# Four layers on one core: the level steps of HGRN2 and 20 low halves move from GpSimd to VectorE

### What does this kernel compute?

```python
bcum = jnp.cumsum(lc, axis=3)          # running sum of log forget gates
pair = jnp.exp(jnp.minimum(bcum[..., :, None, :] - bcum[..., None, :, :], 0.0))
att = jnp.einsum('bhnik,bhnjk,bhnijk->bhnij', qc, kc, pair)
att = jnp.where(causal, att, 0.0)
o_intra = jnp.einsum('bhnij,bhnjv->bhniv', att, vc)
```

### Which lines change?

VectorE makes GpSimd's three steps of each level, right after its own product of that level, and all the low halves. The order in which the items are walked and the places of the buffers are the same; the counts of the semaphores too, except that the first addition counts on VectorE's own step semaphore. GpSimd keeps its fills and its DMA issues.

```diff
-POOL_UNITS = [*range(6, 24, 3), *range(95, 136, 3)]
+POOL_UNITS = []
...
         w.wait_ge(s.hg_up, 8 * g + it.stage + 1)
         dve.tensor_tensor(up(work, size), up(work, size), up(Q[:, :], size), ALU.mult).then_inc(s.hg_q, 1)
+        w.wait_ge(s.hg_kin, g + 1)
+        w.wait_ge(s.hg_down, 8 * g + it.stage + 1)
+        dve.tensor_tensor(down(work, size), down(work, size), down(K[:, :], size), ALU.mult).then_inc(s.hg_k, 1)
+        if it.stage < len(LEVELS):
+            shape = [P, HPC * SEQ // (2 * size), size]
+            end_up = up(F[:, :], size)[:, :, size - 1:size].to_broadcast(shape)
+            end_down = down(F[:, :], size)[:, :, size - 1:size].to_broadcast(shape)
+            dve.tensor_tensor(down(S[:, :], size), down(S[:, :], size), end_up, ALU.add).then_inc(s.dve_step, own.one())
+            w.wait_ge(s.dve_step, own.n)
+            dve.tensor_tensor(up(F[:, :], size), up(F[:, :], size), end_down, ALU.add).then_inc(s.hg_fix, 1)
...
-        elif kind == "hg_exp":
-            size = (LEVELS + [P])[it.stage]
-            work = [m.work_a, m.work_b][it.stage % 2][:, 0:HPC * SEQ]
-            w.wait_ge(s.hg_kin, it.group + 1)
-            w.wait_ge(s.hg_down, 8 * it.group + it.stage + 1)
-            pool.tensor_tensor(down(work, size), down(work, size), down(K[:, :], size), ALU.mult).then_inc(s.hg_k, 1)
...
-                pool.tensor_tensor(down(S[:, :], size), down(S[:, :], size), end_up, ALU.add).then_inc(s.pool_step, own.one())
-                w.wait_ge(s.pool_step, own.n)
-                pool.tensor_tensor(up(F[:, :], size), up(F[:, :], size), end_down, ALU.add).then_inc(s.hg_fix, 1)
```

### Where does the old version spend its time?

The page is one execution under the profiler, slowest core; times in us unless marked ns, Lnnn a source line. Parts: engine busy times, 40 slices in busy tenths (PEclk is TensorE's granted clock), DMA queues, the critical chain, the costliest instruction groups (busy, mean ns, idle before and its releaser), DMA issues.

```text
span 2663.3 us, 38495 instructions
## 1 busy us (share of the span) xinstructions
PE 2571.1 (97%) x16085; PEld 2318.7 (87%) x16085; DVE 1610.9 (60%) x1954; ACT 1261.4 (47%) x1586; POOL 134.3 (5%) x92
## 2 busy tenths in 40 slices
PE   7799999999999998999999999999999989999997
PEld 7778777799998887999999999999988889999886
DVE  4676775466756774666555664565565566666655
ACT  5545755446555643444444443444444444444543
POOL 1220232200000000000000000000000000000000
PEclk9899999999999998999999999999999999999999
DMA  6443444567757784788567666757764547666653
GB/s 197 142 127 119 137 125 135 182 208 244 245 197 244 249 277 141 239 261 259 182 198 256 219 209 209 231 180 229 239 196 157 191 142 240 220 216 218 208 194 131
DMA packets 250463, 532.04 MB, mean 200 GB/s; under 512 B 16440, under 2 KB 18816, under 8 KB 250160
## 3 DMA queue, kind: packets, MB, share of 16 engines
q1 hardware_dynamic: 249232, 526.58, 61.4%
q0 software_dynamic: 896, 2.94, 0.3%
q10 hardware_dynamic: 160, 0.05, 0.0%
HBM read 527.41 MB, written 2.10 MB: 199 GB/s over the span
## 4 chain that ended last, share of the span: by engine, by line
PE 93%; DVE 3%; ACT 2%; issue 1%; DMA 0%; ACTq 0%; DVEq 0%
PE proj L794 15%; PE proj L796 15%; PE proj L795 15%; PE proj L802 13%; PE proj L803 13%; PE proj L804 13%; PE att L842 2%; PE att L825 2%; PE att L929 1%; PE att L885 1%; PE att L947 1%; PE att L975 1%; DVE w_lo L1376 1%; PE att L817 1%; PE att L938 1%
## 5 line engine op out<-in xcount | busy, mean ns | idle before, releaser
L1376 DVE TENSOR_TENSOR w_lo<-raw,w_hi 128x1024 fp32r<-128x1024 f32 (+1 forms) x788 | 972.4, 1236 | 729.4 <-ACT w_hi L1051 727.0
L1051 ACT ACTIVATE w_hi<-raw 128x1024 fp32r<-128x1024 f32 x808 | 845.9, 1052 | 804.5 <-PE proj L796 428.0
L802 PE MATMUL proj<-h_hi,w_hi 128*128 128x256 f32 x2816 | 812.3, 288 | 3.1 <-issue 2.0
L804 PE MATMUL proj<-h_hi,w_lo 128*128 128x256 f32 x2816 | 798.6, 284 | 0.0
L803 PE MATMUL proj<-h_lo,w_hi 128*128 128x256 f32 x2816 | 798.4, 284 | 0.0
L794 PE MATMUL proj<-w_hi,h_hi 128*128 128x512 f32 (+1 forms) x1824 | 733.2, 402 | 4.9 <-POOL w_lo L1534 4.5
L796 PE MATMUL proj<-w_hi,h_lo 128*128 128x512 f32 (+1 forms) x1824 | 713.1, 391 | 0.0
L795 PE MATMUL proj<-w_lo,h_hi 128*128 128x512 f32 (+1 forms) x1824 | 712.2, 390 | 0.0
L802 PEld LDWEIGHTS proj<-h_hi,w_hi 128*128 128x128 f32 x2816 | 542.1, 193 | 7.6 <-issue 4.6
L803 PEld LDWEIGHTS proj<-h_lo,w_hi 128*128 128x128 f32 x2816 | 542.1, 193 | 1.1
L804 PEld LDWEIGHTS proj<-h_hi,w_lo 128*128 128x128 f32 x2816 | 541.5, 192 | 0.0
(11 more groups left out here) (197 smaller groups left out, 1466.1 us busy)
## 6 DMA issues: line engine op xcount, KB each, us to landing
raw<-in_a_w_in SPq DMA_DIRECT2D x320, 512.0 KB, 4.5
raw<-in_mod_w SPq DMA_DIRECT2D x192, 512.0 KB, 4.3
raw<-in_w_in_odd SPq DMA_DIRECT2D x128, 512.0 KB, 4.2
raw<-in_b_w_in SPq DMA_DIRECT2D x128, 512.0 KB, 3.7
raw<-in_w_in_even SPq DMA_DIRECT2D x96, 512.0 KB, 3.6
raw<-in_w_out_even SPq DMA_DIRECT2D x32, 512.0 KB, 3.9
raw<-in_w_out_odd SPq DMA_DIRECT2D x32, 512.0 KB, 6.0
raw<-in_a_w_out SPq DMA_DIRECT2D x32, 512.0 KB, 3.9
```

Source lines behind the costliest of these rows:

```text
L802: pe.matmul(o, hi[:, kk, ws], x_hi[:, xk], start=start and b % 2 == 0, stop=False)
L804: done = pe.matmul(o, lo[:, kk, ws], x_hi[:, xk], start=False, stop=stop and b % 2 == 1)
L1051: act.activation(m.w_hi[u.n % SPLIT_N][:, 0:size], m.raw[i][:, 0:size], ACT.Copy).then_inc(s.hi_ready, 1)
L1376: dve.tensor_tensor(m.w_lo[ring][:, 0:size], m.raw[i][:, 0:size], m.w_hi[ring][:, 0:size].bitcast(F32), ALU.subtract).then_inc(s.lo_dve, 1)
```

### What were the times without the change?

| | value |
|---|---|
| median of 3 runs | 2662.38 us |
| profiled execution, its time | 2665.14 us |
| profiled execution, its span | 2663.3 us |
| PE busy | 2571.1 us (97%) |
| VectorE (DVE) busy | 1610.9 us (60%), 1954 instructions |
| ScalarE (ACT) busy | 1261.4 us (47%) |
| GpSimd (POOL) busy | 134.3 us (5%), 92 instructions |
| share of PE in the chain that ended last | 93% |
| DVE w_lo L1376, all 788 | 972.4 us busy, 1236 ns each |

### Faster or slower?

New time over old: 0.997, so close to no change.

The changed kernel took 2654.82 us (median of 7 runs, 2651.91 to 2659.18) against 2662.38 us before (7 runs, 2659.12 to 2666.48). The ratio is 0.997, with a 95% interval of 0.9959 to 0.9982: 7.56 us less by the medians, 4.8 to 10.9 us by the interval.

The account below looks back on a forecast made before the run. The matrix engine (PE) was taken to bound the kernel, busy for 97% of the span, with only its gaps before 560 us to win or lose. Sum: 2662.4 - 6 - 1.2 - 2 + 2, about 2655 us, range 2644 to 2664.

Parts of the forecast that it names:

- The wait for the first level: PE's 8.8 us wait: upper product 6.7 us earlier, lower product 0.7 us later, gain about 6 us.
- VectorE's load: VectorE's queue: 54 us of work added, 30 to 35 us back from unstretched instructions, net some 20 us more.
- The wait for a low half: PE's 4.5 us wait for a low half made by GpSimd: shrinks by 1.2 us on VectorE.
- The smaller waits: PE's smaller waits in the second group: perhaps 1 to 3 us gained; VectorE's longer queue gives back about 2.
- The way to the other side: At 16 levels, waiting in VectorE's queue costs PE about 0.5 us each, giving 2670 us; chance of slower 0.09.

### Why was the prediction right, and where it was not?

**Main cause.** The change took 7.56 us off by the medians (2662.38 to 2654.82 us). In the kernel before, GpSimd's level steps (for each level of the recurrence a lower product and two additions) held off VectorE's instructions that read two SBUF tensors, and one such stretch lay on PE's path. Rotation instructions of 128x64 and 128x128 (the norm and rotation of queries and keys) stood ahead of the first level's upper product, for which PE waited 8.8 us. Meanwhile GpSimd made the lower products and the additions of the first two levels. With those six GpSimd instructions alone moved to VectorE, the same rotation instructions took 0.22 us instead of up to 1.56 us, the product started 6.6 us earlier, PE waited 2.8 us, and the first layer ended 6.0 us earlier, of 10.0 us with the whole change. (Both are counted in the traces from the same low half at about 100 us; the timed gain was 0.12%, interval 0.02 to 0.21%, of 0.30%.) With everything but those six moved, PE waited 8.8 us again, the layer ended 3.3 us earlier, and the kernel took 0.9996 of the time before (0.9986 to 1.0005). And with additions that nobody waits for put back on GpSimd in the changed kernel it took 2682.65 us, 0.85% over the kernel before (0.70 to 1.00%), while fills in their place left it at 2649.22 us, 0.30% under it.

**The wait for the first level.** Forecast: the six stretched rotation instructions go back to their own length, the product comes 6.7 us earlier, PE then needs the lower product 0.7 us later, a gain of about 6 us. Measured: 6.65 us earlier, the lower product 0.60 us behind, the wait 8.8 to 2.8 us. This step held, term by term.

**VectorE's load.** Forecast: 54 us of work moved to VectorE, 30 to 35 us given back because its own instructions are no longer stretched, a net of some 20 us. Measured: busy 12.9 us more, so about 54 - 13 = 41 us came back. The mechanism was right and the term too small. The largest parts were the low halves (1332 to 1221 ns each up to 560 us, some 13 us), the rotation work (about 11 us) and the upper products (about 1000 to 680 ns, 5 us).

**The wait for a low half.** Forecast: PE's wait of 4.5 us for a low half (w_lo) made by GpSimd shrinks by 2.40 - 1.23 = 1.2 us, because VectorE makes a low half in half the time. It failed: the wait became 5.2 us. The two times were also those of another shape: the low half that PE waits for has 128x512, and it took 1.78 us on GpSimd. The timeline of the kernel before shows why the wait grew, and below it that of the changed kernel:

```profile
82.80 1.22 DVE L1308 SCALAR_TENSOR_TENSOR slot<-slot 128x1024 f32<-128x1024 f32 x1 [4.99 <-ACT slot L993]
83.36 1.78 POOL L1534 TENSOR_TENSOR w_lo<-raw,w_hi 128x512 fp32r<-128x512 f32 x1 [9.76 <-ACT w_hi L1051]
...
84.06 2.17 DVE L1311 SCALAR_TENSOR_TENSOR slot<-slot 128x1024 f32<-128x1024 f32 x1
```

```profile
85.28 1.22 DVE L1308 SCALAR_TENSOR_TENSOR slot<-slot 128x1024 f32<-128x1024 f32 x1 [4.99 <-ACT slot L993]
...
86.54 1.22 DVE L1311 SCALAR_TENSOR_TENSOR slot<-slot 128x1024 f32<-128x1024 f32 x1
...
87.69 1.28 DVE L1386 TENSOR_TENSOR w_lo<-raw,w_hi 128x512 fp32r<-128x512 f32 x2
88.42 0.58 PE L794 MATMUL proj<-w_hi,h_hi 128*128 128x256 f32 x1 [5.25 <-DVE w_lo L1386]
```

GpSimd, with a queue of its own, put the low half in between L1308 and L1311 (and L1311 paid, 2.17 us where it takes 1.22 in the changed kernel), and PE went on at 85.20 us, 2.40 us after the start of L1308. On VectorE the low half stands behind both, and PE goes on at 88.42 us, 3.14 us after the start of L1308. The forecast went by the length of one instruction; what decided was its turn in VectorE's queue.

**The smaller waits.** Forecast: 1 to 3 us in the second group of heads, and 2 us given back by VectorE's longer queue. Measured: 3.1 us between the first and fifth product of the first group (45.37 us before, 42.23 us after, and 42.26 us in the kernel that moved all but the first two levels), and only 0.8 us from the second group's first product to the end of the layer (220.73 and 219.93 us). Between the two stretches 0.6 us were lost. The place was wrong, and so in part was the kind. A second stretch of rotation work is no longer held off there, and with all but the first two levels moved PE was idle for 5.3 us between those products instead of 6.6. But in the changed kernel it was idle for 5.9 us there, only 0.7 less. The other 2.5 us are busy time, 36.33 us where it was 38.80, at a granted clock of 0.96 where it was 0.90. The forecast had no term for the clock. What VectorE's queue gave back is small: 0.7 us at the low half above, and at most the 0.6 us between the stretches.

**The way to the other side.** The rival was that each level would wait its turn in VectorE's queue, ScalarE would stand before each next exponential, since GpSimd had run ahead of VectorE, and PE would lose 0.5 us at each of 16 levels. It did not happen. The second product of the first group starts 5.70 us after the first in the changed kernel (109.83 to 115.53) where it was 3.77 us, so VectorE does pace the levels there. But PE's waits on the mask step fell from 5.8 to 4.4 us, and its idle time from about 100 us to the end of the first layer fell from 34.7 to 26.9 us.

**The total.** The four terms, -6 - 1.2 - 2 + 2, gave 2655 us; the time was 2654.82 us. In the traces the first term was -6.0, the low half +0.7, and everything behind the first level -4.0, of which 1.9 us are less waiting and 2.1 us PE's busy time at the higher clock, where the forecast had -2 + 2. The closeness is partly luck: one term had the wrong sign (-1.2 for +0.7), two that cancelled stood for -4.0, and the forecast gain of 7.2 us stands beside 10.0 us in the traces after 100 us and 7.6 us by the medians, with executions of one kernel 7 us apart.

The Trainium skill, in "SBUF — State Buffer", section "SBUF: two separate sides", states that GpSimd and VectorE share one pair of ports under "an exclusive lock, not a bandwidth split", which a VectorE instruction with two SBUF inputs takes only against a GpSimd instruction that reads SBUF. The traces agree: rotation instructions of 0.22 us took up to 1.56 us beside an addition or product of GpSimd and stayed at 0.22 us beside a fill, and an instruction with a PSUM input kept 0.74 us beside additions.

### What carries over to other kernels?

GpSimd's elementwise work on SBUF was not free parallel work here. Look at VectorE's instructions of one shape that read two SBUF tensors: if they take longer than their shortest time while GpSimd is busy, GpSimd's time is charged to VectorE too. What it costs is decided by where it falls: here one stretch, ahead of a product that PE waited for, carried most of the gain. Fills on GpSimd did no harm here; moving work to an in-order queue costs a little where it then stands behind something long (0.7 us here).

### What was not expected of the hardware?

Granted clock of PE by windows, first the kernel before, then the one with idle fills (us, PE busy, granted clock, DMA share, GB/s):

```profile
750.00:800.00 50.00, 50.00 (x357) 0.93 0.56 183
```

```profile
750.00:800.00 50.00, 50.00 (x411) 1.00 0.59 188
```

Both kernels run the same part of the program there, some microseconds apart, and PE is busy for all 50.00 us. Yet in one the clock was at its lower level of 1.2 GHz for part of the stretch (0.93 on average, so about 50 x 0.07 = 3.5 us of work lost, an estimate) and in the other at 2.4 GHz throughout. The change is not the reason: the changed kernel, whose first layer takes the same time as that of the kernel with idle fills within 0.1 us, also has 0.93 there. What is the reason stays open. So two single traces can differ by 3.5 us that the change did not cause; the stretches after 600 us were therefore left out of every comparison of traces, and what a small change does was read from matched instructions near it. The same holds for the time before 100 us: the step from one low half (at 22.64 us in the kernel before) to the next took 5.1 us in two of the eight traces and 6.7 us in the other six.

The hold-off also showed how it can multiply. The idle additions were busy for 68.8 us in all and cost 28 to 33 us of the whole kernel, some four times what GpSimd's real level steps had cost (8.4 us, 2660.51 to 2652.16). VectorE's own level steps, which the next exponentials wait for, were then among the instructions held off (the lower products at 1.16 us, 0.68 without the additions), and PE's granted clock fell too.
